# The low part of each weight unit moves from early in VectorE's turn to its end

## What was changed

In the loop over the turns of VectorE, the call that makes the low part of weight unit `now + 4` is moved from behind the attention, q and merged low parts to the end of the turn. Nothing else is changed: the turns of ScalarE, the order on TensorE, the loads and the buffers are as before. What now comes ahead of it in a turn, where the turn has it, is: rotating q, the low part of k, the convolution step, the softmax denominators, adding the attention output, scaling the scores, the attention gate and its low part, the mix of the convolution branch and its low part, the merge, and the first half's merged low part.

```diff
                 if now in (Y + 2, Y + 3):
                     merged_lo(1, now - Y - 2)
-                weights_lo(now + AHEAD)
                 if last in (Q + SLABS - 1, Q + 2 * SLABS - 1):
                     for t in range(TT):
                         rotate_q(TT * ((last - Q) // SLABS) + t)
...
                     merge((last - YAB) // SLABS)
                 if now in (YAB + 2 * SLABS + 1, YAB + 2 * SLABS + 2):
                     merged_lo(0, now - YAB - 2 * SLABS - 1)
+                weights_lo(now + AHEAD)
```

## What the kernel has to compute

```python
h = rmsnorm(x, g_pre)
proj = jnp.einsum('btd,de->bte', h, w_in)
xc, bg, cg, zc, q, k, v, za, ga, gb = jnp.split(proj, SPLIT_IDX, axis=-1)
ua = jax.nn.silu(zc) * short_gated_conv(xc, bg, cg, w_conv)
ya = jnp.einsum('btc,cd->btd', ua, w_proj_conv)
q, k = rope(q), rope(k)          # v is left as it is
ub = jax.nn.silu(za) * sliding_window_attention(q, k, v, sinks)
yb = jnp.einsum('bta,ad->btd', ub, w_proj_attn)
merged = jax.nn.sigmoid(ga) * ya + jax.nn.sigmoid(gb) * yb
y = jnp.einsum('btd,de->bte', merged, w_out)
return x + rmsnorm(y, g_post)
```

## The kernel as it stood

| what | value |
|---|---|
| median of 3 runs | 313.05 us (312.63 to 313.08) |
| time of the profiled execution | 313.43 us |
| its span on the slowest core (core 2) | 311.6 us |
| spans of all cores | 308.5 to 311.6 us |
| TensorE busy | 293.8 us (94%) |
| VectorE busy | 214.4 us (69%) |
| ScalarE busy | 174.3 us (56%) |
| DMA queue of the kernel, share of 16 engines | 46.1% |
| share of TensorE in the chain that ended last | 81% |

### One profiled run, no edit

The page is one execution under the profiler, slowest core; times in us unless marked ns, Lnnn a source line. Parts: engine busy times, 40 slices in busy tenths (PEclk is TensorE's granted clock), DMA queues, the critical chain, the costliest instruction groups (busy, mean ns, idle before and its releaser), DMA issues.

```text
span 311.6 us, 4710 instructions; the slowest of 8 cores (308.5 to 311.6 us)
## 1 busy us (share of the span) xinstructions
PE 293.8 (94%) x1845; PEld 265.8 (85%) x1845; DVE 214.4 (69%) x367; ACT 174.3 (56%) x299; POOL 4.4 (1%) x18
## 2 busy tenths in 40 slices
PE   6589999989989999999999999999999998999992
PEld 4479888989989999999999999888888886888881
DVE  1377888995959687886969399984544458466615
ACT  3546455457486677768585857784355443334320
POOL 1000000000000000000000000000000000000001
PEclk9869999999999999999999999999999999999999
DMA  5953783455443334444443333646455563353003
GB/s 161 348 193 128 227 311 136 137 163 181 165 169 137 135 138 135 146 145 168 165 177 149 137 135 137 218 187 227 179 189 215 157 247 137 137 193 143 0 2 135
DMA packets 8661, 51.31 MB, mean 165 GB/s; under 512 B 1344, under 2 KB 1600, under 8 KB 3008
## 3 DMA queue, kind: packets, MB, share of 16 engines
q1 hardware_dynamic: 8640, 51.02, 46.1%
HBM read 49.96 MB, written 1.05 MB: 164 GB/s over the span
## 4 chain that ended last, share of the span: by engine, by line
PE 81%; DVE 9%; DMA 3%; ACT 2%; issue 2%; SPq 1%; DVEq 0%; POOLq 0%; POOL 0%; ACTq 0%
PE ring_ps L308 33%; PE ring_ps L318 30%; PE side_ps L318 7%; DVE w_lo L730 3%; DMA x_rows<-x 3%; PE side_ps L426 2%; PE side_ps L412 2%; PE side_ps L401 2%; DVE att L727 1%; PE ring_ps L369 1%; PE ring_ps L363 1%; DVE qu L730 1%; PE side_ps L350 1%; ACT w_hi L528 1%; DVE h_lo L730 1%
## 5 line engine op out<-in xcount | busy, mean ns | idle before, releaser
L730 DVE TENSOR_TENSOR w_lo<-w_raw,w_hi 128x1024 fp32r<-128x1024 f32 x90 | 109.6, 1222 | 63.8 <-ACT w_hi L528 63.6
L528 ACT ACTIVATE w_hi<-w_raw 128x1024 fp32r<-128x1024 f32 x90 | 93.8, 1055 | 53.1 <-PE ring_ps L318 43.6
L308 PE MATMUL ring_ps<-h_hi,w_lo 128*128 128x256 f32 (+1 forms) x320 | 91.1, 285 | 0.0
L308 PE MATMUL ring_ps<-h_hi,w_hi 128*128 128x256 f32 (+1 forms) x320 | 90.3, 282 | 0.0
L308 PE MATMUL ring_ps<-h_lo,w_hi 128*128 128x256 f32 (+1 forms) x320 | 90.3, 282 | 0.0
L308 PEld LDWEIGHTS ring_ps<-h_lo,w_hi 128*128 128x128 f32 x320 | 60.9, 190 | 0.3
L308 PEld LDWEIGHTS ring_ps<-h_hi,w_lo 128*128 128x128 f32 x320 | 60.8, 190 | 0.3
L308 PEld LDWEIGHTS ring_ps<-h_hi,w_hi 128*128 128x128 f32 x320 | 60.8, 190 | 0.0
L318 PE MATMUL ring_ps<-w_hi,h_lo 128*128 128x512 f32 x96 | 37.5, 391 | 0.0
L318 PE MATMUL ring_ps<-w_hi,h_hi 128*128 128x512 f32 x96 | 37.4, 389 | 0.0
L318 PE MATMUL ring_ps<-w_lo,h_hi 128*128 128x512 f32 x96 | 37.4, 389 | 0.0
(11 more groups left out here) (111 smaller groups left out, 371.4 us busy)
## 6 DMA issues: line engine op xcount, KB each, us to landing
w_raw<-weights SPq DMA_DIRECT2D x44, 1024.0 KB, 4.8
w_raw<-weights SPq DMA_DIRECT2D x2, 512.0 KB, 9.2
x_rows<-x SPq DMA_DIRECT2D x2, 512.0 KB, 10.7
out<-zc SPq DMA_DIRECT2D x4, 256.0 KB, 2.2
zc<-x SPq DMA_DIRECT2D x1, 512.0 KB, 3.4
prob<-g_post SPq DMA_DIRECT2D x1, 512.0 KB, 6.1
mask<-masks SPq DMA_DIRECT2D x1, 384.0 KB, 9.5
rope<-tables SPq DMA_DIRECT2D x1, 192.0 KB, 9.8
```

Of the source, the lines that this page charges most:

```text
L308: ins = nc.tensor.matmul(dst, w[:, kt, :], moving[:, kt, cols], start=kt == 0 and n == 0, stop=kt == KT - 1 and n == 2)
L528: return nc.scalar.activation(dst, src, ACT.Copy)
L730: return nc.vector.tensor_tensor(dst, a, b, ALU.subtract)
```

## Measured

New time over old: 0.9929, so faster.

| what | before | after |
|---|---|---|
| median | 313.19 us (312.63 to 313.92, 6 runs) | 311.16 us (6 runs, of which 5 lie at 310.22 to 311.49) |
| ratio, with its 95% interval | | 0.9929 (0.9908 to 0.9949) |
| time of the profiled execution | 313.43 us | 310.22 us |
| spans of all cores | 308.5 to 311.6 us | 306.0 to 308.4 us |

Two executions after the change, with a lower clock granted to the cores of one die (0.81 to 0.93 against 0.98 to 0.99), took 346.37 and 337.50 us; neither counts in the ratio, only the first counts in the median of six, and without it the median of the other five is 310.89 us.

What follows compares the result with a forecast made beforehand. TensorE was taken to bound the kernel, busy 293.8 of 311.6 us. Sum: 313.05 - 1.5 (merge) - 1.3 (scores) + 1.2 (q low part) = 311.4 us, range 310.4 to 312.8.

Steps and rivals of the forecast that it cites:

- The merge: At 262 us, first merge add: with the merge ahead of the weight low part, TensorE's 1.5 us wait goes.
- The scores: At 90 us, wait for the attention low part, late from earlier VectorE turns: the 1.3 us wait should go.
- The k low part: Weight low part no longer fills VectorE's wait before k; first q low part comes about 1.2 us later, TensorE waits.
- The second of the two waits for a q low part: TensorE's second q wait, of two totalling 1.2 us, the longer 0.9: it stays.
- Everywhere else: Where TensorE runs ahead of VectorE's work, the move costs nothing and gains nothing.

## Looking back

### Why the prediction was right

The prediction was 311.4 us, and the kernel took 311.16 us (313.19 us before, ratio 0.9929, 0.9908 to 0.9949). The change moved the making of each weight unit's low part (the raw weights less their rounded high part, which ScalarE makes), 1.2 us on VectorE, from an early place in VectorE's turn to a late one, its end. The main cause of the gain: two single waits of TensorE, the engine that bounds the kernel, were made by a weight low part standing ahead of more urgent work on VectorE, and both are gone, 1.5 us at the merge and 1.3 us at the attention scores. A third wait, for the first q low part, grew by 1.1 us. The effects can be measured without the start-up, which differs from core to core, as the stretch of TensorE between two fixed points, the first q transposes (near 48 us) and the transposes behind the first half's merge (near 260 us). The change shortened this stretch from 214.2 to 212.0 us, by 2.2 us, with the cores of one kernel within 0.1 us of each other. Step by step:

- The merge. It was said that with the merge ahead of the weight low part TensorE would not wait for the merge add, worth 1.5 us. With the late place in that one turn alone the wait vanished and the kernel took 311.79 us against 312.99 us. Right; the stretch became 1.7 us shorter.
- The scores. It was said that the wait called "issue" at 90 us was for the attention low part, that it came from delays in earlier turns, and that it would go, worth 1.3 us. Right in the result: with the late place in turn 15 alone, some 15 us ahead of the scores, it vanished, the kernel took 311.77 us against 312.99 us, and the stretch became 1.55 us shorter. Only loosely right in the reason: the prediction started from VectorE's 2.72 us stand for a high part at 78 us. That stand is itself a consequence. ScalarE made that high part late because it had waited 1.58 us for the first softmax reciprocals, and these stood behind a weight low part one turn before. With turn 15 alone changed the stand shrank to 1.33 us. Whether moving the call in one of the turns between would have closed the wait too was not measured.
- The k low part. It was said that the weight low part which filled an idle gap of VectorE ahead of the low part of k for free would now, behind it, delay the q low parts by 1.2 us, and that TensorE would wait for that. Right: with the late place in turn 5 alone the kernel took 314.01 us against 313.04 us, the first q wait rose from 0.27 to 1.4 us and the stretch by 1.1 us. With all turns late but that one the stretch was 1.3 us shorter than with all turns late, so the term of 1.2 us was of the right size.
- The second of the two waits for a q low part. It was said to stay. It shrank by 0.1 us, from 0.95 to 0.83 us.
- Everywhere else. It was said that the move neither costs nor gains where TensorE does not wait for VectorE. Right for the time: with the late place in all turns but the eleven around these three waits (5, 12 to 20 and 74) the kernel took 313.13 us against 312.99 us, ratio 1.0000, although VectorE's idle time before weight low parts was 20 us less. The stretch shows a gain of 0.2 us, all of it ahead of 90 us; behind that nothing changed.

The forecast change was 1.6 us and the measured one 2.2 us by the stretch and by the ratio (1.6 to 2.9 us by its interval), 2.0 us by the medians. The missing 0.6 us is the sum of small things that the prediction left out: removing the waits of the merge and of the scores was worth some 0.2 us more each than the idle time that the profile lists for them, and the other turns gave 0.2 us. The start-up is no part of the gain that can be counted on: core 2 was 4.1 us shorter in the changed kernel's profiled execution (311.6 to 307.5 us), but 1.7 us of that lay ahead of the first q transposes (48.77 to 47.04 us), 1.1 us of it because its first rows of x had landed at 11.4 us and not at 12.5 us.

### What to carry to other kernels

When engines run fixed programs, order each engine's turn by how soon another engine needs each result, and put work with slack last (here a low part that is needed four units later, some 11 us at the 2.7 us of a unit near the merge); but only the few turns in which the bounding engine actually waits will pay. Before moving slack work, look for places where it fills a wait for free: moved behind that wait it lengthens a busy stretch by its full duration. So the best order measured here kept one of 84 turns as it was (310.37 us, and 1.3 us less between the two fixed points than with all turns moved). A wait can be made many us before the place where the profile shows it; follow it back through each engine to the first operation that stood behind something that could wait. And where an effect is smaller than what the start-up varies, compare the time between two instructions of the trace on every core: here that tells 0.2 us apart where the times of the kernels do not.

### What the runs showed of the hardware that was not expected

What one VectorE instruction takes of the engine's time depends on its neighbours. Timeline of the changed kernel:

```profile
46.60 0.69 DVE L790 TENSOR_TENSOR att<-att 128x512 f32<-128x512 f32 x1
47.21 3.49 DVE L730 TENSOR_TENSOR w_lo<-w_raw,w_hi 128x1024 fp32r<-128x1024 f32 x3
```

Three weight low parts of 1.22 us each take 3.49 us, not 3.66 us, and the first begins at 47.21 us, 0.08 us before the operation ahead of it has ended (46.60 + 0.69 = 47.29). So neighbours overlap by about 0.08 us. Elsewhere in the same timeline, a weight low part at 41.77 us begins 0.03 us after the k low part, which works on half of the partitions, has ended (39.48 + 2.26 = 41.74), and the rotation of q at 43.03 us again 0.03 us after that weight low part (43.00). Here there is a gap and no overlap on both sides of the weight low part: about 0.1 us lost for each. The Trainium skill, page "VectorE: DVE Perf Modes", section "Two Vector instructions with no wait between them", gives a rule of this kind: "A held instruction starts only when every earlier Vector instruction has finished", and an instruction is held, among other cases, when it reads from or writes to SBUF or PSUM at another start quadrant (a quadrant is 32 partitions) than the last one that read or wrote in that memory. The trace agrees at these places: the k and q low parts end by reading partitions 64 and up of PSUM and SBUF, the weight low part reads SBUF from partition 0 and does not touch PSUM, and the rotation behind it, which reads PSUM from partition 0, still starts late.

In the turns of the q units the late place brings most of the weight low parts next to each other and away from the half-partition operations. That explains most likely why, with all turns late but turn 5, the q waits were 0.8 to 1.0 us and not 1.2 us: from the k low part to the first q low part VectorE took 10.00 us there (51.26 - 41.26) and 10.12 us in the kernel before (50.85 - 40.73), and TensorE's second q transposes started 3.51 us behind the first and not 3.62 us. No run isolated it.
